# Hybrid decoder trunk: one merged order per tile and layer, gate and up as separate steps, scores two units ahead, sample attention in small pieces

## The chip, the cores and the metric

The kernel runs on one Trainium2 chip, on 8 cores at once. Each core takes one prompt sequence (2048 tokens plus 16 meta tokens) and 16 of the 128 sample sequences (4 new tokens each); all weights are read by every core. The metric is the device time in microseconds of the slowest core.

## What is computed

Four layers, each with a mixer and a feed-forward, and an RMS norm before and after each:

```python
for l in range(DEPTH):                      # 4
    hn = rms_norm(x, pre_mix_norm[l])
    z = hn @ w_in[l]                        # 1024 -> 512 q, 128 k, 128 v, 512 xb, 512 gate
    q, k, v, xb, gate = split(z)
    o_att = attention(rope(q), rope(k), v)  # window 128, sinks; samples use 128 cached keys
    h = rg_lru(conv4(xb)); o_lru = h * gelu(gate)
    merged = concat(rms_norm(o_att), rms_norm(o_lru))
    x = x + rms_norm(merged @ w_out[l], post_mix_norm[l])
    hf = rms_norm(x, pre_ffn_norm[l])
    f = (silu(hf @ w_gate[l]) * (hf @ w_up[l])) @ w_down[l]     # d_ff = 2816
    x = x + rms_norm(f, post_ffn_norm[l])
```

Outputs are y for prompt and samples, and the last keys, values, recurrent states and convolution inputs of each layer.

## The kernel before

**Tiling.** Activations lie transposed (features on partitions, tokens on the free axis), so every projection is a chain of 8 (or 11) matmuls of 128x128 weights by up to 512 tokens into one PSUM bank. Tokens are cut into four tiles of 512; tile 0 also carries 64 sample tokens and 16 meta tokens (80 columns, a second piece `si` of each step). Tiles 0 and 1 go through all four layers in turns, then tiles 2 and 3; x, act and F1 have room for two tiles.

**Order by plan.** The class `Plan` writes one list of steps by hand; each engine's program walks the list and issues what it has in that step, with semaphore waits. So each engine's queue is in order, and the list sets what stands behind what. `merge` takes several lists of (cost, step) and always takes the next step from the list that has used the smallest share of its total cost. `build` goes through 16 slots (tile, layer). In slot i the mixer of tile m and the feed-forward of tile f (the one of the slot before) are laid beside each other in three merges: the head (xb and gate projections and the first query/key groups) with `lag`, the chain post1 to pre2 of f; then `body` (recurrence, the other queries and keys, sample attention, attention) with the whole feed-forward `ff`; then the output projection `out` with `tail`, the chain post2 to pre of f for its next layer. After the last slot stands the last feed-forward alone.

**A chain** (`post_pre_list`) is, for each of 8 chunks of 128 features: VectorE scales the chunk into one of two buffers tmpa (`nap`, line 1131), GpSimd adds it to x (line 1350), ScalarE squares x (line 947), TensorE adds the squares up by a matmul with ones (line 772). Then ScalarE takes Ln and Exp for rstd (lines 957, 959; `nrs`), and VectorE scales the 8 chunks into act (line 1125).

**Feed-forward.** A step `gu` is a gate and an up projection (line 759) for each piece of the tile; ScalarE takes Tanh (line 1092), VectorE two products (1290, 1296). After 11 of them come 8 down products (line 906), twice. Banks 0 to 3 are a ring for all of these; 4 and 5 serve scores and recurrence gates, 7 values and mixer norms, 6 feed-forward norms.

**Attention** works on units (128 queries, one of two key heads): scores (line 811), Exp (1045), mask (1224), values (828, 830), Ln and Exp of the denominator (1061, 1063), product (1241). Scores run one unit ahead. `attn` is an output norm in one step, directly behind values. **Samples** (`smp_new`, four `smp_grp`, `smp_end`): a group loads cached keys and values of 4 sequences (`kc_load`, lines 1438, 1441), transposes keys (850), copies (1070), scores (862), Exp (1075), mask (1258), values (875), all in one step, before the prompt's units.

**Weights.** GpSimd issues all weight loads (line 1347) into a ring of 8 slots, 6 ahead (`weight`); each waits for the matmuls that used the slot before. 89 loads per tile and layer. **x** of tiles 2 and 3 is loaded by SyncE (`x_in`) once all of y of the tile before is written (`y_out`).

## Time and profile before

| | us |
|---|---|
| median of 3 runs | 4405.29 (4352.42 to 4660.49) |
| profiled run | 4318.36 |
| its span, slowest core | 4317.3 |
| spans of the 8 cores | 4285.0 to 4317.3 |
| TensorE busy in the span | 3422.4 |
| VectorE, ScalarE, GpSimd busy | 2006.6, 2090.7, 1667.7 |

The page gives busy shares of the whole span. The windows view gives them for a stretch, with the clock granted to TensorE (1.00 is 2.4 GHz, 0.50 is 1.2 GHz). One passage of a tile through one layer shows there as a stretch from one output projection to the next; the 16 of them and the last feed-forward are 17 passes. The trace used is that of core 2, the slowest.

### The profile page before, as it was taken

To read this page: it belongs to the slowest core of one execution; us is meant where nothing else is said; L and a number is where in the kernel's file an instruction comes from. 1 tells how busy PE (TensorE), PEld (TensorE's weight loads), DVE (VectorE), ACT (ScalarE), POOL (GpSimd) and SP (SyncE) were. 2 spreads that over 40 slices of the span, in tenths; PEclk is the share of its full clock that TensorE was granted. 3 is DMA by queue.
4 is the path that set the end of the run, shared out by engine and by line. 5 is a ranking of instruction groups with operands and counts; after the bars stand their busy time and mean duration, and the time that the engine had idled before them with its cause. 6 is when DMAs were issued, how large, how long until landed. Compare 5 with 4: busy or idle time off the path is not lost.

```text
span 4317.3 us, 62491 instructions; the slowest of 8 cores (4285.0 to 4317.3 us)
## 1 busy us (share of the span) xinstructions
PE 3422.4 (79%) x17909; PEld 1522.6 (35%) x18248; DVE 2006.6 (46%) x3604; ACT 2090.7 (48%) x3581; POOL 1667.7 (39%) x2419
## 2 busy tenths in 40 slices
PE   5379776788777797867976869898888888888877
PEld 2134333344332343323432324343333333333333
DVE  3344453444543544534444434545455464545442
ACT  4444554545454455545444534545454555555531
POOL 3234253242541433424423334343535253534432
PEclk9579988999898898989998989999999999999988
DMA  7158467676475684664756847676767768685866
GB/s 133 19 89 129 69 93 96 96 102 105 69 109 75 104 130 65 103 88 68 114 83 124 132 100 127 101 131 96 124 102 119 116 103 129 97 140 90 136 100 121
DMA packets 285686, 445.72 MB, mean 103 GB/s; under 512 B 87600, under 2 KB 90160, under 8 KB 285232
## 3 DMA queue, kind: packets, MB, share of 16 engines
q0 software_dynamic: 231840, 405.04, 61.5%
q1 hardware_dynamic: 53520, 36.66, 3.5%
q8 instruction: 165, 2.70, 0.3%
q14 instruction: 161, 1.32, 0.1%
HBM read 836.16 MB, written 18.51 MB: 198 GB/s over the span
## 4 chain that ended last, share of the span: by engine, by line
PE 54%; DVE 13%; ACT 11%; issue 10%; POOL 6%; DMA 5%; SPq 1%; DVEq 0%; ACTq 0%; POOLq 0%; another core or an unknown queue 0%
PE P L759 30%; PE P L906 13%; DVE tmpa L1131 4%; POOL x L1350 4%; PE P L895 4%; DVE act L1125 3%; PE P L772 2%; ACT sq L947 2%; ACT L1061 1%; DMA wsl<-w_gate_u 1%; PE P L828 1%; ACT arena L1061 1%; DVE arena L1241 1%; DMA wsl<-w_up_u 1%; ACT L1092 1%
## 5 line engine op out<-in xcount | busy, mean ns | idle before, releaser
L759 PE MATMUL P<-act,wsl 128*128 128x512 bf16 (+1 forms) x10020 | 2060.0, 360 | 186.6 <-DVE act L1125 73.1
L759 PEld LDWEIGHTS P<-act,wsl 128*128 128x128 bf16 x10240 | 901.3, 102 | 1268.4 <-issue 447.2
L906 PE MATMUL P<-H,wsl 128*128 128x512 bf16 (+1 forms) x3448 | 672.8, 348 | 6.5 <-issue 2.1
L1350 POOL TENSOR_TENSOR x<-x,tmpa 128x512 f32<-128x512 f32 (+1 forms) x320 | 381.9, 1202 | 411.9 <-DVE tmpa L1131 369.0
L1290 DVE SCALAR_TENSOR_TENSOR tmpf<-tmpf,P 128x512 f32<-128x512 f32 (+1 forms) x440 | 260.9, 593 | 496.7 <-ACT tmpf L1092 496.3
L772 PE MATMUL P<-sq,ones 128*128 128x512 bf16 (+1 forms) x699 | 229.0, 361 | 317.6 <-ACT sq L947 313.1
L1092 ACT ACTIVATE tmpf<-P 128x512 f32<-128x512 f32 (+1 forms) x440 | 229.4, 525 | 515.2 <-PE P L759 490.5
L906 PEld LDWEIGHTS P<-H,wsl 128*128 128x128 bf16 x3520 | 300.0, 99 | 330.5 <-issue 28.7
L1296 DVE TENSOR_TENSOR H<-P,tmpf 128x512 bf16<-128x512 f32 (+1 forms) x440 | 264.7, 602 | 107.7 <-PE P L759 78.9
L1347 POOL DMA_DIRECT2D wsl<-w_down_u x256 | 138.3, 542 | 411.2 <-PE P L759 408.8
L895 PE MATMUL P<-act,wsl 128*128 128x512 bf16 (+1 forms) x1255 | 279.4, 374 | 14.4 <-DVE act L1139 6.5
L947 ACT ACTIVATE sq<-x 128x512 bf16<-128x512 f32 (+1 forms) x320 | 173.4, 556 | 235.6 <-POOL x L1350 136.1
L1347 POOL DMA_DIRECT2D wsl<-w_gate_u x352 | 198.1, 563 | 228.1 <-PE P L759 215.3
L1347 POOL DMA_DIRECT2D wsl<-w_in_u x336 | 186.3, 558 | 223.8 <-PE P L759 163.3
L1092 ACT ACT_TABLE_LOAD x133 | 170.6, 1283 | 184.9 <-PE P L759 183.1
L1347 POOL DMA_DIRECT2D wsl<-w_up_u x352 | 192.4, 547 | 159.4 <-PE P L759 137.8
L1201 DVE TENSOR_TENSOR tmpa<-P,rope_sb 128x512 f32<-128x512 f32 (+1 forms) x120 | 70.6, 595 | 353.5 <-PE P L759 350.2
L772 PEld LDWEIGHTS P<-sq,ones 128*128 128x128 bf16 x720 | 68.3, 98 | 463.2 <-issue 430.5
L947 ACT ACTIVATE sq<-F 128x512 bf16<-128x512 f32 (+1 forms) x400 | 209.0, 547 | 46.1 <-DVE F L1303 17.7
L1387 POOL TENSOR_TENSOR arena<-arena 128x512 f32<-128x512 f32 (+1 forms) x80 | 86.4, 1081 | 363.3 <-DVE arena L1172 363.3
L1241 DVE TENSOR_TENSOR arena<-P,arena 64x256 f32<-64x256 f32 (+1 forms) x272 | 109.7, 403 | 221.4 <-ACT arena L1063 219.4
L1131 DVE SCALAR_TENSOR_TENSOR tmpa<-F,prm_sb,rstd_mw 128x512 f32<-128x512 f32 x128 | 161.3, 1292 | 70.0 <-POOL x L1350 64.0
(147 smaller groups left out, 3730.5 us busy)
## 6 DMA issues: line engine op xcount, KB each, us to landing
wsl<-w_gate_u POOLq DMA_DIRECT2D x352, 256.0 KB, 5.7
wsl<-w_up_u POOLq DMA_DIRECT2D x352, 256.0 KB, 6.3
wsl<-w_down_u POOLq DMA_DIRECT2D x256, 352.0 KB, 6.9
wsl<-w_in_u POOLq DMA_DIRECT2D x336, 256.0 KB, 5.4
wsl<-w_out_u POOLq DMA_DIRECT2D x128, 256.0 KB, 4.0
yT<-x SPq DMA_DIRECT2D x32, 256.0 KB, 4.9
x<-xT_in SPq DMA_DIRECT2D x24, 256.0 KB, 5.5
rope_sb<-rope SPq DMA_DIRECT2D x12, 512.0 KB, 6.8
```

The lines of the kernel that those rows point to most:

```text
L759: ins = mm(P[bank.bank][:, 0:n], lhsT=w[:, kc, :], rhs=act[:, kc, XC(s)], start=(kc == 0), stop=(kc == 7))
L772: mm(P[bank][:, 0:n], lhsT=ones[:], rhs=sq[bank, s.u[1] % 3][:, 0:n], start=(s.c == 0), stop=(s.c == nch - 1)).then_inc(S["ss"].h, S["ss"] ...
L895: ins = mm(P[s.bank.bank][:, 0:n], lhsT=w[:, kc, :], rhs=act[:, kc, XC(s)], start=(kc == 0), stop=(kc == 7))
L906: ins = mm(P[s.bank.bank][:, 0:n], lhsT=w[:, kc, :], rhs=H[:, kc, s.lo:s.hi], start=(kc == 0), stop=(kc == 10))
L947: fn(sq[bank, u % 3][:, 0:n], src, AF.Square).then_inc(S["sq"].h, S["sq"].tick(*s.u))
L1092: fn(tmpf[s.tb % 2][:, 0:n], P[s.bank.bank][:, 0:n], AF.Tanh, scale=0.5).then_inc(S["ft"].h, S["ft"].tick(s.tb))
L1131: stt(tmpa[s.ta % 2][:, 0:n], F1[:, c, FC(s)], prm[:, l, gcol + c:gcol + c + 1], rs, ALU.mult, ALU.mult).then_inc(S["ta"].h, S["ta"].tick( ...
L1241: ins = tt(oTt[ps, 2 * g:2 * g + 2, 0:nq], pvv[:, half, :, 0:nq], dvv[:, half, :, 0:nq], ALU.mult)
L1290: stt(tf, tf, 1.0, P[s.bank.bank][:, 0:n], ALU.add, ALU.mult).then_inc(S["sg"].h, S["sg"].tick(s.tb))
L1296: ins = tt(H[:, c, lo:hi], P[s.bank2.bank][:, 0:n], tf, ALU.mult)
L1347: nc.gpsimd.dma_start(out=wsl[i % NRING][:, 0:nk * 128], in_=src.rearrange("p k n -> p (k n)")).then_inc(sg.h, sg.tick(i))
L1350: tt(x[:, c, XC(s)], x[:, c, XC(s)], tmpa[s.ta % 2][:, 0:n], ALU.add).then_inc(S["res"].h, S["res"].tick(s.nn, c))
```

## The change

- `build` makes one merge per slot: the mixer list of m now holds the chain post2 to pre that feeds m (`chain[i]`), head, recurrence, queries and keys, attention, carry, output projection and the chain post1 to pre2; the other list is the feed-forward of f. Costs are rewritten (a projection in the mixer list costs nearly nothing).
- `gu` becomes two steps, `gg` (gate) and `gu` (up), per piece of the tile.
- Scores run two units ahead. The attention norm becomes two steps (`att_sq`, `att_fin`), behind the next scores, on a ring bank, with two sqa buffers.
- Sample attention becomes 18 small steps and a norm, laid evenly between the prompt's steps, on ring banks and in arena space of its own; keys are loaded after the transpose and values after the value products.
- One rstd buffer of each kind instead of two.
- In a chain the sum follows three chunks behind instead of two.
- In the last layer the sum x + tmpa goes to F1, each chunk of y is written from there as soon as it is there, and the chunk of x of tile t+2 is loaded right behind; a semaphore for each chunk.

The core of the diff (the costs of other lists are changed in the same way):

```diff
+RS_NUM = {"fw": 1, "mw": 1, "fn": 1, "mn": 1, "a": 1}
...
     def post_pre_list(self, post, pre, t, l, lpre, st_post, bank):
...
+            f = 1.0 if si == len(subs_of(t)) - 1 else 0.3
...
-                out.append((1.2, lambda c=c, si=si: self.nap(post, st_post[si]["nn"], t, l, si, c)))
+                out.append((1.3 * f, lambda c=c, si=si: self.nap(post, st_post[si]["nn"], t, l, si, c)))
...
-                if pre is not None and c >= 2:
-                    out.append((0.2, lambda c=c, mm=mm: mm(c - 2)))
+                if pre is not None and c >= 3:
+                    out.append((0.0, lambda c=c, mm=mm: mm(c - 3)))
...
+                out.append((2.0 * f, lambda si=si, st=st: self.nrs(pre, st["nn"], t, lpre, si, 8, bank, st[7])))
                 for c in range(8):
-                    out.append((0.8, lambda c=c, si=si, st=st: self.nap(pre, st["nn"], t, lpre, si, c)))
+                    out.append((0.9 * f, lambda c=c, si=si, st=st: self.nap(pre, st["nn"], t, lpre, si, c)))
...
-            out.append((1.8, xb))
+            out.append((0.1, xb))
...
-            out.append((3.6, qk))
+            out.append((0.2, qk))
...
     def att_list(self, t, l):
...
+        out = [(1.2, lambda: scores(0))]
+        if len(units) > 1:
+            out.append((1.2, lambda: scores(1)))
         pend = []
         for i in range(len(units)):
-            if i + 1 < len(units):
-                out.append((1.4, lambda i=i: scores(i + 1)))
-            out.append((1.4, lambda i=i: values(i)))
+            if i + 2 < len(units):
+                out.append((1.4, lambda i=i: scores(i + 2)))
             if pend:
-                out.append((2.0, lambda p=pend.pop(0): att_norm(p)))
+                out.append(pend.pop(0))
+            out.append((1.8, lambda i=i: values(i)))
             if units[i][5]:
-                pend.append(i)
+                pend += norm_list(i)
+        out += pend
+        return self.beside(out, self.sample_list(l)) if t == 0 else out
...
+        return [(0.7, sq), (1.6, fin)]
...
+        out = [(0.2, lambda: self.add("smp_load", l=l, g=0)), (0.5, new), (1.0, lambda: tr(0))]
         for g in range(4):
-            out.append((3.0, lambda g=g: grp(g)))
-        out.append((4.0, end))
-        return out
+            out.append((1.0, lambda g=g: sc(g)))
+            if g < 3:
+                out.append((1.0, lambda g=g: tr(g + 1)))
+            out.append((0.8, lambda g=g: pv(g)))
+        out += [(1.0, end), (1.0, fin)]
+        return out + self.att_norm_list(0, l, 0, 0, NSMP, 3, lambda: None)
...
+                for si, (lo, hi) in enumerate(subs):
+                    f = 1.75 if hi - lo > 128 else 0.35
+                    out.append((f, lambda si=si, gate=gate: gate(si)))
+                    out.append((f, lambda si=si, up=up: up(si)))
...
+        chain = {0: self.pre_list("pre", 0, 0, 6), 1: self.pre_list("pre", 1, 0, 6)}
...
+            if i in chain:
+                mix += chain[i]
             if m is not None:
                 t, l = m
+                mix += self.head_list(t, l)
+                lru = self.lru_lists(t, l)
                 qk = self.qk_list(t, l)
-                self.merge(self.head_list(t, l) + qk[:3], lag)
...
+                mix += self.lru_norm_list(t, l) + self.att_list(t, l)
+                mix.append((0.1, lambda t=t, l=l: self.add("carry", t=t, l=l)))
                 out, osts = self.out_list(t, l)
+                mix += out + self.post_pre_list("post1", "pre2", t, l, l, osts, 7)
...
+                ff, sts = self.ffn_list(ft, fl)
+                if fl < DEPTH - 1:
+                    chain[i + 1] = self.post_pre_list("post2", "pre", ft, fl, fl + 1, sts, 6)
                 else:
+                    chain[i + 1] = self.post_pre_list("post2", None, ft, fl, None, sts, 6)
...
-            self.merge(out, tail)
-            if m is not None:
-                lag = self.post_pre_list("post1", "pre2", t, l, l, osts, 7)
+            self.merge(mix, ff)
+        self.merge(chain[len(slots) + 1])
...
+                elif s.kind == "smp_tr" and s.g < 3:
                     q.wait_ge(S["str"], S["str"].at(l, s.g))
+                    k_load(s.g + 1, l)
+                elif s.kind == "smp_pv" and s.g < 3:
                     q.wait_ge(S["spv"], S["spv"].at(l, s.g))
-                    kc_load(s.g + 1, l)
+                    v_load(s.g + 1, l)
...
+                elif s.kind == "nap" and s.item[0] == "post2" and l == DEPTH - 1:
+                    c, n = s.c, s.hi - s.lo
+                    q.wait_ge(S["res"], S["res"].at(s.nn, c))
...
+                        dma(out=yT[c, :, NSMP + 512 * t:NSMP + 512 * t + 512], in_=F1[:, c, o:o + 512]).then_inc(S["d_y"].h, S["d_y"].tick(t, c))
+                        if t < 2:
+                            sg = S["d_xc%d" % c]
+                            col0 = TA + 512 * t
+                            dma(out=x[:, c, XO[t]:XO[t] + 512], in_=xT_in[c, :, col0:col0 + 512]).then_inc(sg.h, sg.tick(t + 2, c))
```

## Rows read from the trace of the kernel before

**Rows 1.** The page, part 1: busy time of each engine, share, instructions.

```profile
PE 3422.4 (79%) x17909; PEld 1522.6 (35%) x18248; DVE 2006.6 (46%) x3604; ACT 2090.7 (48%) x3581; POOL 1667.7 (39%) x2419
```

**Rows 2.** Windows, one per pass: stretch, length, busy time (instructions), clock, DMA, GB/s.

```profile
0.00:256.00 256.00, 122.23 (x758) 57.40 (x769) 88.11 (x228) 116.36 (x238) 69.89 (x122) 0.71 0.47 74
256.00:528.00 272.00, 225.86 (x1436) 107.59 (x1460) 130.13 (x257) 130.23 (x248) 100.75 (x151) 0.93 0.66 103
528.00:838.00 310.00, 233.16 (x1280) 104.63 (x1303) 138.05 (x291) 155.80 (x284) 119.90 (x180) 0.88 0.67 93
838.00:1111.00 273.00, 227.56 (x1433) 108.35 (x1459) 131.03 (x259) 130.62 (x250) 100.38 (x151) 0.92 0.65 97
...
1999.00:2300.00 301.00, 223.81 (x1425) 107.17 (x1451) 129.71 (x251) 129.11 (x241) 103.36 (x154) 0.89 0.59 102
2300.00:2559.00 259.00, 201.45 (x886) 84.63 (x901) 116.36 (x175) 118.75 (x183) 97.24 (x133) 0.89 0.67 115
...
3247.00:3475.00 228.00, 195.84 (x882) 83.01 (x897) 115.41 (x175) 119.32 (x182) 97.20 (x133) 0.96 0.70 113
```

**Rows 3.** Windows inside a pass of tile 2 or 3.

```profile
3220.00:3290.00 70.00, 54.45 (x217) 21.28 (x220) 42.83 (x50) 35.42 (x58) 40.73 (x45) 0.93 0.57 89
3290.00:3395.00 105.00, 98.20 (x475) 44.46 (x482) 48.17 (x72) 51.44 (x73) 48.12 (x71) 1.00 0.86 139
3395.00:3453.00 58.00, 46.35 (x207) 18.22 (x209) 26.83 (x60) 35.00 (x58) 8.88 (x18) 0.91 0.55 90
...
3333.00:3360.00 27.00, 26.89 (x135) 12.69 (x136) 5.25 (x7) 10.98 (x16) 13.95 (x19) 1.00 1.03 178
```

**Rows 4.** Timeline of a chain: start, length, engine, line, operation [idle before].

```profile
3247.74 4.05 DVE L1125 SCALAR_TENSOR_TENSOR act<-x,prm_sb,rstd_fw 128x512 bf16<-128x512 f32 x6
...
3252.61 1.64 POOL L1350 TENSOR_TENSOR x<-x,tmpa 128x512 f32<-128x512 f32 x1 [9.05 <-DVE tmpa L1131]
...
3254.35 2.94 DVE L1131 SCALAR_TENSOR_TENSOR tmpa<-F,prm_sb,rstd_mw 128x512 f32<-128x512 f32 x2 [1.23 <-POOL x L1350]
...
3258.52 2.94 DVE L1131 SCALAR_TENSOR_TENSOR tmpa<-F,prm_sb,rstd_mw 128x512 f32<-128x512 f32 x2 [1.23 <-POOL x L1350]
```

**Rows 5.** Waits (us in total, times, longest), and the window of the first reload.

```profile
ACT sq L947 <- DMA x<-xT_in: 85.9, 3, 37.4
...
2253.00:2293.00 40.00, 2.29 (x7) 0.51 (x6) 6.52 (x7) 2.63 (x5) 11.38 (x12) 0.56 0.61 164
```

**Rows 6.** Sample groups: windows; DMA issues of 680 to 750, us to landing.

```profile
687.00:745.00 58.00, 29.73 (x213) 13.99 (x216) 15.80 (x38) 15.37 (x27) 14.45 (x23) 0.80 0.75 86
...
130.00:186.00 56.00, 14.04 (x159) 9.11 (x158) 16.28 (x40) 17.98 (x34) 16.56 (x20) 0.50 0.28 24
...
wsl<-w_up_u POOLq DMA_DIRECT2D x8, 256.0 KB, 9.3
...
arena<-cache_k POOLq DMA_DIRECT2D x4, 128.0 KB, 4.3
```

**Rows 7.** Windows at the end of the program.

```profile
4148.00:4170.00 22.00, 5.38 (x13) 1.12 (x11) 11.12 (x11) 8.55 (x14) 16.73 (x15) 0.59 0.59 139
...
4293.00:4317.00 24.00, 0.17 (x1) 0.00 (x0) 8.40 (x8) 2.60 (x3) 11.41 (x8) 0.55 0.23 87
```

**Rows 8.** Groups by line, ScalarE: count, busy us, mean ns, idle before it.

```profile
L1092 ACT ACT_TABLE_LOAD x133 | 170.6, 1283 | 184.9 <-PE P L759 183.1
L1023 ACT ACT_TABLE_LOAD x80 | 102.6, 1283 | 18.4 <-DVE arena L1166 17.8
...
L1061 ACT ACT_TABLE_LOAD x60 | 77.0, 1283 | 50.6 <-PE P L830 50.0
```

**Rows 9.** The page: part 5, VectorE beside a gate and up; part 6, landing.

```profile
L1290 DVE SCALAR_TENSOR_TENSOR tmpf<-tmpf,P 128x512 f32<-128x512 f32 (+1 forms) x440 | 260.9, 593 | 496.7 <-ACT tmpf L1092 496.3
...
L1296 DVE TENSOR_TENSOR H<-P,tmpf 128x512 bf16<-128x512 f32 (+1 forms) x440 | 264.7, 602 | 107.7 <-PE P L759 78.9
...
wsl<-w_gate_u POOLq DMA_DIRECT2D x352, 256.0 KB, 5.7
```

More of the change, by code:

```diff
@@ L232, in post_pre_list @@
         out = []
-        nsub = len(subs_of(t))
-        sts = []
-        for si in range(nsub):
+        for si in range(len(subs_of(t))):
             st = {}
-            sts.append(st)
+            f = 1.0 if si == len(subs_of(t)) - 1 else 0.3
             def sq(c, si=si, st=st):
@@ L680, in build_once @@
         for kind, wide in (("fw", 512), ("mw", 512), ("fn", 80), ("mn", 80), ("a", 128)):
-            for i in range(2):
+            for i in range(RS_NUM[kind]):
                 rstd[kind, i] = sb("rstd_%s%d" % (kind, i), [128, wide])
```

412 lines of the change are left out of this document (202 added, 210 removed).

## Prediction, made before the changed kernel ran

> **What bounds the kernel now.** I read the page first [rows 1]: TensorE is busy 79% of the span, ScalarE 48%, VectorE 46%, GpSimd 39%. No engine is full; TensorE comes nearest, and 895 us of its span are idle. The reader should next see where. I cut the span at the end of each output projection into 17 passes (one per tile and layer, and a last one with the final feed-forward alone) and took the windows [rows 2]. There are four kinds: the first pass (256 us, nothing beside it), passes of tile 0 (310 us), of tile 1 (272 us) and of tiles 2 and 3 (228 us), plus two that are long by a reload (301 and 259 us). A pass loses time twice: TensorE is idle (32 us of 228, 45 us of 273, 77 us of 310), and its clock is granted at 1.2 instead of 2.4 GHz for a while. A mean of 0.96 over 228 us is 18 us at the lower level, which costs about 7 us; 0.92 over 273 us costs 17; 0.88 over 310 us about 27. Taking idle and clock away leaves the work at full clock: 188 us (tiles 2, 3), 210 us (tile 1), 206 us (tile 0). This floor doesn't change: the same matmuls are issued.
>
> Inside a late pass [rows 3] the merged stretch 3290 to 3395 has TensorE at 94% and full clock. The losses lie in the two stretches that are merged otherwise: the norm chains around the output projection (3220 to 3290: 54 of 70 us busy) and attention (3395 to 3453: 46 of 58 us, clock 0.91). The chain of waits in the first is the norm chain of [rows 4]: VectorE scales a chunk into one of two buffers, GpSimd adds it to x. One VectorE pair starts at 3254.35 and the next at 3258.52, so 2.1 us per chunk; eight chunks are 17 us, the sum and rstd about 3, eight closing scalings 0.68 us each 5: 25 us, twice per pass.
>
> **The change part by part.**
>
> *One merge per pass.* Today the feed-forward covers only the middle; chains get 8 groups of the output projection or 14 of the head. Now every piece of the mixer list (chain, head, recurrence, attention, output, chain) stands against feed-forward pieces. By the costs in the new lists a late pass has 99.9 in the mixer list and 118.8 in the feed-forward list; a chain costs 21.3, or 21% of the feed-forward. That is 528 matmuls at 0.20 us (135 in 26.89 us, [rows 3]) = 106 us, so a chain gets 23 us of cover, and attention (34.4) gets 36 us beside its own matmuls. The chain needs 25 us, and VectorE now has some 6 gate and up pairs in between, 1.2 us each [rows 9]: 25 to 32 us against 23 plus 2 of sums. I take 5 us lost per chain, 10 per pass (bounds 0 and 14), for 15 idle now plus clock. Attention: scores two units ahead take exponential and mask off the wait; I leave 5 of its 12 idle us. For late weights and the recurrence, where GpSimd stands in its queue, 4 us, for the clock 3. A late pass becomes 188 + 22 = 210 us (bounds 198 and 222). Seven fill 2559 to 4148, 1589 us: now 1470, minus 119.
>
> *Tile 1.* 210 + 25 = 235 us: the partner is tile 0 with its extra 80 columns. Passes 256 to 528 gives 235 for 272.
>
> *Sample pieces* (four times, tile 0). Today four groups run as blocks: 687 to 745 has TensorE 30 of 58 us busy at clock 0.80 [rows 6]. Each group waits in place on transpose, copy, scores, exponential, mask, and only then is the next cache load issued. Now 18 small steps are spread over attention, and keys are loaded as soon as the transpose is done. One wait can stay: the key load of group g+1 is issued after transpose g and used two steps on, about 7 us later. It lands in 4.3 us when the queue is empty but weights beside it take 9.3 [rows 6], and TensorE, in order, waits for it: bounds 0 and 5 us, I take 4, three times. Behind that transpose wait all gates and scores, and behind the value loads on GpSimd's queue the next weights. So tile 0: 206 + two chains 10 + two small-column chains 4 + attention 7 + these loads 12 + clock 8 + rest 5 = 252 us (bounds 228 and 285). Three passes of tile 0 and two of tile 1 fill 528 to 1999, 1471 us: now 3 x 252 + 2 x 235 = 1226, minus 245.
>
> *Output and reload of x.* Today SyncE waits for all eight chunks, writes y, waits for it, loads x: 2253 to 2293 holds 2.3 us of TensorE work, and ScalarE waits 85.9 us in three waits for x, the longest 37.4 [rows 5]. Now y is built in F, each chunk written and reloaded alone while the chain runs. A landing of some 6 us lies under seven squares; I leave 2 us. SyncE has 8 to 16 more issues in its queue behind waits for adds, with nothing late behind them. Pass 1999 to 2300 goes from 301 to 237, pass 2300 to 2559 from 259 to 212: minus 111, of which some 70 is the reload.
>
> *First and last pass.* In the first nothing is merged. Sample blocks take 56 us there with 14 busy [rows 6]; beside the prompt's attention some 30 vanish. But the post chain that ran beside the next head now stands at the end with no cover: 25 us and the small columns 6, with a boundary wait of 5. I take 256 to 262 (bounds 235 and 285). At the end, the bare chain 4148 to 4170 (5.4 us busy) moves beside a feed-forward: minus 22; the last chain 4293 to 4317 stays, y per chunk saves 1 [rows 7]. 169 becomes 146.
>
> *Edits at no cost*: one rstd buffer instead of two (its next user comes a whole chain later in queue order; the cover is the sums between, and if it were gone, 1.3 us per norm), the larger arena, ring banks for norms and sample pieces (four banks, each user 1.7 us of TensorE apart, 7 us for a release; a late one holds the next gate).
>
> *ScalarE's tables.* Ln, Sqrt and Gelu need a load when they follow Tanh, and Tanh one when it follows them: 133 loads ahead of the gates' Tanh, 80 ahead of the recurrence's root, 60 ahead of the values' Ln, 1.28 us each [rows 8]. Today an attention norm follows its values directly and shares the load; now a gate can fall between. Added loads: at least none, at most two for each of 72 norms and some for chains, near 300. I take 100: 128 us on an engine idle half the time, hidden except in attention, and counted in the 5 and 7 us. The Trainium skill (ScalarE: Activation LUTs, Rules for kernel authors) speaks against this edit: it asks to group functions by table set and finish one before the next, and What ACT_TABLE_LOAD costs puts a switch at 2.66 us with its drain. The rows show 1.28 us; by the page's figure the 100 would take an estimated 266 us of ScalarE, still not full over the whole.
>
> **The sum.** 262 + 235 + 1226 + 237 + 212 + 1470 + 146 = 3788 us, against the span of 4317. Around the span lies 1 us (4318.36 profiled). The other runs shown stand higher than the profiled one, 4352 the lowest and 4405 the median, 0.8% to 2%; so I put the time to be measured 1% above the sum: 3830 us, 11% under the profiled run and 13% under the median.
>
> **Rivals.**
> - *ScalarE's switches set the pace in attention.* If 300 loads come, each 1.28 us plus a gap of 0.1, and half are on the path, that is about 200 us more: 4030. For it: gates and Ln alternate at about one gate per 2.9 of mixer cost, and ScalarE is 60% busy in that window. Against: much of attention lies beside down products, which have no Tanh.
> - *Stalls only move.* If the in-order pair VectorE/GpSimd holds the chains to what they are now and the passes stay at 222, only reload, sample gap and end pay: 4317 - 70 - 3 x 33 - 22 = 4126. For it: the alternation of [rows 4] is untouched, and VectorE gets gates in between. The shared port of the Trainium skill (SBUF — State Buffer, SBUF: two separate sides), one engine blocking the other for a whole instruction, would stretch it. The trace agrees: two scalings beside adds take 2.94 us where six closing ones take 4.05.
> - *Slower: weights come late.* Loads are asked 6 ahead, so a unit can't be used faster than landing time / 6. Now 5.7 us at the median [rows 9], 9.3 beside cache loads [rows 6], and 1424 units (89 per tile and layer, 16 times) in 4317 us is 3.0 us each. If denser demand and a blocked GpSimd lifted issue to use above 18 us, the kernel would be slower than before; at 20 us 1424 x 3.33 = 4740. Against: at 1.03 of the DMA engines' share TensorE still ran at 99.6% [rows 3]. It decides from 18 us on.
>
> **How the numbers follow.** Forecast 0.62 (its own range 3690 to 3960), switches 0.17, stalls move 0.13, weights late 0.05, and 0.03 for other losses. The first two are faster by over 2%; of "stalls move" about half could slide to within 2% when the first pass and tile 0 also take their upper bounds. About 2% is what a measurement of this kernel can tell from no change. Faster 0.87, same 0.07, slower 0.06. The range, 3690 to 4120, takes in the two nearer rivals.
>
> **What would show it.** Right: windows of late passes near 210 us with clock over 0.97, no stretch of 20 us with TensorE under 40% except in the first and last pass, the wait for x gone, no bare chain before the last feed-forward. Wrong: late passes at 220 or more; over 250 table loads ahead of the gates' Tanh; long waits of TensorE on cache_k or on weights; a first pass beyond 285 us.

## The result, and the profile after

The changed kernel takes 4381.6 us (median of 8 runs, 4379 to 4549; the three above 4500 have one die at a lower clock, and such runs are left out of every comparison below). Its ratio to the kernel before, run beside it, is 1.0104 with a 95% interval of 1.007 to 1.0137: 1% slower, which is within the 2% that count here as no change. The forecast was 3830 us with a range of 3690 to 4120, so the gain of 11% did not come.

The page of the changed kernel: the span, part 1, one row of part 5 and one of part 6.

```profile
span 4379.5 us, 63007 instructions; the slowest of 8 cores (4348.4 to 4379.5 us)
PE 3492.2 (80%) x18248; PEld 1533.7 (35%) x18248; DVE 2033.4 (46%) x3596; ACT 2350.8 (54%) x3777; POOL 1668.0 (38%) x2419
...
L801 PE MATMUL P<-sq,ones 128*128 128x512 bf16 (+1 forms) x720 | 244.1, 365 | 367.4 <-ACT sq L976 361.9
...
wsl<-w_gate_u POOLq DMA_DIRECT2D x352, 256.0 KB, 4.9
```

Against [rows 1] VectorE and GpSimd are unchanged, and ScalarE has 260 us more to do in 196 more instructions. Weights land a little sooner than in [rows 9] (4.9 against 5.7 us). Late weights are no large part of the loss: over the eight cores TensorE's waits for them add up to 35 to 73 us, where they were 10 to 26.

Windows, one per pass as in [rows 2], of core 1 (passes 2, 3 and 4, then 8 and 9, a late pass, the last one):

```profile
225.00:471.00 246.00, 194.88 (x1198) 89.36 (x1196) 111.89 (x211) 134.16 (x228) 84.16 (x126) 0.90 0.59 90
471.00:786.00 315.00, 245.10 (x1456) 112.58 (x1455) 145.50 (x319) 176.02 (x315) 121.13 (x187) 0.88 0.62 93
786.00:1053.00 267.00, 218.57 (x1330) 100.48 (x1329) 131.86 (x232) 145.35 (x244) 99.11 (x142) 0.94 0.61 99
...
1976.00:2249.00 273.00, 224.08 (x1334) 102.26 (x1333) 131.74 (x232) 145.95 (x244) 99.09 (x142) 0.93 0.57 89
2249.00:2513.00 264.00, 215.71 (x1021) 92.37 (x1019) 119.60 (x194) 139.28 (x206) 103.04 (x145) 0.90 0.70 118
...
3243.00:3482.00 239.00, 199.57 (x901) 84.09 (x900) 116.92 (x175) 137.05 (x196) 97.22 (x134) 0.95 0.68 108
...
4206.00:4379.00 173.00, 147.38 (x668) 65.23 (x666) 71.89 (x96) 45.30 (x69) 66.20 (x88) 0.94 0.77 136
```

The start gained (first two passes 471 for 528). Pass 8 is shorter (273 for 301) because it no longer holds a reload: with the chain post2 at the head of the next slot, the chunks of x are asked for at 2302 and at 2551 us, in passes 9 and 10. Passes 8 to 10 together take 788 us for 790. The late passes lost: 239 us where [rows 2] has 228, with ScalarE at 137 us in 196 instructions where it had 119 in 182. Inside the late pass (the norm chains, the middle, attention; 222 of its 239 us), beside [rows 3]:

```profile
3243.00:3305.00 62.00, 53.37 (x224) 22.35 (x223) 37.76 (x45) 29.16 (x43) 31.86 (x37) 0.94 0.62 100
3305.00:3400.00 95.00, 76.71 (x363) 33.76 (x361) 47.63 (x62) 48.69 (x71) 48.80 (x65) 0.96 0.75 124
3400.00:3465.00 65.00, 53.24 (x245) 21.01 (x246) 28.78 (x66) 51.95 (x72) 12.34 (x25) 0.94 0.61 91
```

The chains' stretch got better (86% busy for 78%), the middle worse (81% for 94%), and in attention ScalarE is busy 52 of 65 us. What it does there is in the timeline of ScalarE in that stretch:

```profile
3418.74 1.28 ACT L1122 ACT_TABLE_LOAD   x1
3420.03 0.60 ACT L1122 ACTIVATE tmpf<-P 128x512 f32<-128x512 f32 x1
3420.53 1.08 ACT L1075 ACTIVATE arena<-P 128x512 bf16<-128x512 f32 x2
3421.63 1.28 ACT L1005 ACT_TABLE_LOAD   x1
3422.92 0.37 ACT L1005 ACTIVATE rstd_a<-P,epsc 128x128 f32<-128x128 f32 x1
3423.38 0.31 ACT L1007 ACTIVATE rstd_a<-rstd_a 128x128 f32<-128x128 f32 x1
3423.71 1.28 ACT L1122 ACT_TABLE_LOAD   x1
3425.00 0.60 ACT L1122 ACTIVATE tmpf<-P 128x512 f32<-128x512 f32 x1
3425.61 1.28 ACT L1089 ACT_TABLE_LOAD   x1
```

A gate's Tanh (L1122) falls between the Ln of a norm (L1005) and that of the values (L1089); each costs a load of its own. In the attention stretches of both kernels, 3395 to 3453 of before first, ScalarE's loads are

```profile
L1092 ACT ACT_TABLE_LOAD x3 | 3.8, 1283 | 2.3 <-PE P L759 2.2
L1061 ACT ACT_TABLE_LOAD x3 | 3.8, 1283 | 1.8 <-PE P L830 1.8
```

```profile
L1122 ACT ACT_TABLE_LOAD x9 | 11.5, 1283 | 1.7 <-PE P L788 1.6
L1089 ACT ACT_TABLE_LOAD x6 | 7.7, 1283 | 0.1
L1005 ACT ACT_TABLE_LOAD x3 | 3.8, 1283 | 0.1
```

so 12 of the 13 loads that a late pass gained (33 for 20) stand in attention, with next to no idle time before them. Groups by line of ScalarE, beside [rows 8]:

```profile
L1122 ACT ACT_TABLE_LOAD x219 | 281.0, 1283 | 128.7 <-PE P L788 125.8
L1089 ACT ACT_TABLE_LOAD x85 | 109.1, 1283 | 6.4 <-PE P L859 4.7
...
L986 ACT ACT_TABLE_LOAD x60 | 77.0, 1283 | 23.8 <-PE P L801 22.5
L1005 ACT ACT_TABLE_LOAD x49 | 62.9, 1283 | 4.5 <-PE P L806 3.8
```

All groups together are 550 loads where the kernel before has 354. The idle time before them is what tells most: before, the loads ahead of the gates had 184.9 us of idle time in front of them (133 of them), now 128.7 for 219. The slack in which a load costs nothing has shrunk while the loads grew. TensorE, for its part, waits 361.9 us for the norms' squares where it waited 313.1.

### The profile page after: what moved, and what is told of

Its sections match the earlier page's. It is cut to its first block, busy times and chain, and to the rows that moved or that the text cites. A ratio compares the mean times of both kernels' runs of the same rounds, so it can differ in the third digit from the quotient of the medians.

```text
span 4379.5 us, 63007 instructions; the slowest of 8 cores (4348.4 to 4379.5 us)
## 1 busy us (share of the span) xinstructions
PE 3492.2 (80%) x18248; PEld 1533.7 (35%) x18248; DVE 2033.4 (46%) x3596; ACT 2350.8 (54%) x3777; POOL 1668.0 (38%) x2419
## 4 chain that ended last, share of the span: by engine, by line
PE 50%; ACT 15%; DVE 12%; issue 12%; POOL 6%; DMA 3%; DVEq 0%; ACTq 0%; SPq 0%; POOLq 0%
PE P L788 27%; PE P L934 11%; PE P L923 5%; POOL x L1386 3%; ACT L1122 3%; DVE tmpa L1163 3%; PE P L801 2%; DVE arena L1194 2%; ACT tmpf L1122 2%; ACT L1089 2%; ACT sq L976 1%; DVE act L1157 1%; POOL arena L1423 1%; DMA x<-xT_in 1%; ACT L1005 1%
## 5 line engine op out<-in xcount | busy, mean ns | idle before, releaser
L788 PEld LDWEIGHTS P<-act,wsl 128*128 128x128 bf16 x10240 | 889.4, 102 | 1211.1 <-issue 395.7
L934 PE MATMUL P<-H,wsl 128*128 128x512 bf16 (+1 forms) x3520 | 751.4, 370 | 53.3 <-DVE H L1331 29.3
L801 PE MATMUL P<-sq,ones 128*128 128x512 bf16 (+1 forms) x720 | 244.1, 365 | 367.4 <-ACT sq L976 361.9
L934 PEld LDWEIGHTS P<-H,wsl 128*128 128x128 bf16 x3520 | 310.8, 104 | 438.5 <-issue 173.0
L1386 POOL TENSOR_TENSOR x<-x,tmpa 128x512 f32<-128x512 f32 (+1 forms) x280 | 315.5, 1134 | 377.2 <-DVE tmpa L1163 362.6
L1122 ACT ACTIVATE tmpf<-P 128x512 f32<-128x512 f32 (+1 forms) x440 | 227.3, 524 | 249.0 <-PE P L788 243.3
L1122 ACT ACT_TABLE_LOAD x219 | 281.0, 1283 | 128.7 <-PE P L788 125.8
L1194 DVE SCALAR_TENSOR_TENSOR arena<-F,prm_sb,arena 128x512 f32<-128x512 f32 (+1 forms) x240 | 228.5, 952 | 23.0 <-ACT arena L1032 5.2
L1382 POOL DMA_DIRECT2D wsl<-w_out_u x128 | 68.0, 531 | 345.8 <-PE P L788 279.0
L1338 DVE TENSOR_TENSOR F<-P,F 128x512 f32<-128x512 f32 (+1 forms) x160 | 94.9, 596 | 180.1 <-PE P L934 180.1
## 6 DMA issues: line engine op xcount, KB each, us to landing
x<-xT_in SPq DMA_DIRECT2D x24, 256.0 KB, 14.1
```

What stands on the lines that cost most here:

```text
L788: ins = mm(P[bank.bank][:, 0:n], lhsT=w[:, kc, :], rhs=act[:, kc, XC(s)], start=(kc == 0), stop=(kc == 7))
L801: mm(P[bank][:, 0:n], lhsT=ones[:], rhs=sq[bank, s.u[1] % 3][:, 0:n], start=(s.c == 0), stop=(s.c == nch - 1)).then_inc(S["ss"].h, S["ss"] ...
L934: ins = mm(P[s.bank.bank][:, 0:n], lhsT=w[:, kc, :], rhs=H[:, kc, s.lo:s.hi], start=(kc == 0), stop=(kc == 10))
L1122: fn(tmpf[s.tb % 2][:, 0:n], P[s.bank.bank][:, 0:n], AF.Tanh, scale=0.5).then_inc(S["ft"].h, S["ft"].tick(s.tb))
L1194: stt(uu[:, p0:n], F1[:, XB0 + c, xl - 3 + j:xl - 3 + j + npr], cw[j], uu[:, p0:n], ALU.mult, ALU.add).then_inc(S["cv"].h, S["cv"].tick(k, j))
L1382: nc.gpsimd.dma_start(out=wsl[i % NRING][:, 0:nk * 128], in_=src.rearrange("p k n -> p (k n)")).then_inc(sg.h, sg.tick(i))
```

## The experiments

Four questions: does one of the parts do harm by itself, is TensorE or the order of the lists the floor, what do the table loads cost, and what is each small part worth. "Before" in these comparisons runs beside each on the same chip (4314 to 4342 us).

### Three merges per pass kept, all other edits made

The costs of head, queries and keys, values, recurrence and output go back to those of before with it.

```diff
-            self.merge(mix, ff)
+                self.merge(self.head_list(t, l) + qk[:3], lag)
+            self.merge(body, ff)
+            self.merge(out, tail)
+                lag = self.post_pre_list("post1", "pre2", t, l, l, osts, 7)
...
```

> The changed kernel with one part undone: the old order of three merges per slot (head beside the chain post1 to pre2 of the other tile, recurrence and attention beside the feed-forward, output projection beside the chain post2 to pre of the other tile), with the old costs of head, recurrence and output; gate and up as two steps, scores two ahead, split attention norm, spread sample pieces and the reload by chunks stay. Theory 1 (the mixer list of a slot is now one serial path that holds both chains, which before ran beside the other tile's head or output projection): the late passes go back to about 228 us and the early gains stay, 4200 us or less. Theory 2 (ScalarE's table switches set the pace): the switches stay, 4330 to 4400 us. Theory 3 (gate and up as separate steps or the spread sample pieces are what costs): 4350 us or more.

Measured 4128.0 us (4124 to 4145), ratio 0.957 (0.954 to 0.960). Of the kernels that leave nothing out none is clearly faster; it is 4.3% under the kernel before and 5.8% under the changed one. So the small edits together gain, and the single merge gives it all back. The first theory's number (4200 us or less) is met; the second took for granted that the switches stay, and they fell from 550 to 409. It has 409 loads; two groups of them, and the windows of a tile 0 pass and a late pass (core 0):

```profile
L1134 ACT ACT_TABLE_LOAD x148 | 189.9, 1283 | 106.4 <-PE P L800 104.5
...
L1101 ACT ACT_TABLE_LOAD x67 | 86.0, 1283 | 22.7 <-PE P L871 20.7
```

```profile
1053.00:1342.00 289.00, 231.91 (x1279) 103.98 (x1303) 136.55 (x289) 160.31 (x288) 117.10 (x176) 0.89 0.64 100
3071.00:3297.00 226.00, 198.18 (x884) 84.29 (x900) 114.07 (x175) 122.44 (x185) 98.33 (x133) 0.95 0.70 113
```

### The reload alone, in the kernel before

```diff
+                    to = F1[:, c, FC(s)] if s.item[0] == "post2" and l == DEPTH - 1 else x[:, c, XC(s)]
...
-                    if t >= 2:
-                        q.wait_ge(S["d_y"], S["d_y"].at(t - 2))
```

> The kernel before with one part of the change alone: y built in F, each chunk written at once and the chunk of x of tile t+2 loaded right behind it. All theories: the two stretches without TensorE work (2253 to 2293 and 2518 to 2551 in the kernel before) shrink from 40 and 33 us to under 10, so 4250 us on a core that took 4317, 1.5% less. If the pre chain of the new tile then waits as long on something else, less than 30 us.

Measured 4268 to 4288 us, ratio 0.991 (0.988 to 0.993); by the lengths of the passes 42 us (4275 for 4317). The two reload passes are 275 and 242 us for 301 and 259. ScalarE's wait for x (us, times, longest) went only from 85.9 [rows 5] to

```profile
ACT sq L946 <- DMA x<-xT_in: 44.2, 13, 16.9
```

The three long stops became 13 shorter ones; in the changed kernel they are 14 with 55.3 us. The landings of the chunks in the changed kernel, first and second reload (issues of 2250 to 2520 and of 2513 to 2620):

```profile
x<-xT_in SPq DMA_DIRECT2D x8, 256.0 KB, 11.3
```

```profile
x<-xT_in SPq DMA_DIRECT2D x8, 256.0 KB, 9.7
```

In the kernel of this experiment they are 5.3 and 7.5 us, and in the kernel before, asked for in one block, 5.5 and 4.0. I had put 6, and hoped for 70 us.

### Costs and structure apart

Costs of before in the single merge, new costs in three merges, and new costs in two merges (but for the output projection's, which is the old one): one with everything up to attention, one with output projection and chains. One line of the first stands for all costs (head, queries and keys, values and recurrence change in the same way):

```diff
-        return self.with_sums(group, "post1", t, l, 7, sts, 0.1), sts
+        return self.with_sums(group, "post1", t, l, 7, sts, 1.8), sts
...
```

> The changed kernel, one merge per slot kept, with the costs of the kernel before for head, queries and keys, recurrence, its norm and the output projection. It tells the costs apart from the structure. Theory 1 (the serial mixer list of one merge): both chains are still in the serial path, so a late pass stays within 8 us of the changed kernel's 241 and the whole between 4290 and 4400 us. Theory 4 (only the costs were bad: the recurrence got too little cover): late passes near 228 us or less, the whole under 4200 us, as with three merges.

> The variant with three merges (4128 us) with the costs of the changed kernel in all lists. If structure is all that matters, within 30 us of 4128. If the low costs starve recurrence of cover, 4200 us or more. In one merge the low costs were better than the old ones (4380 against 4531), so they may be here too: 4100 or less.

> The changed kernel with two merges per slot: head, recurrence, attention beside the feed-forward, then the output projection and the chain post1 to pre2 beside the chain post2 to pre of the other tile. One chain is out of the mixer list, the other still in the serial path, and no feed-forward covers either. Theory 1 (serial path): the path is shorter than the changed kernel's by one chain (25 us) but the chains now share VectorE and GpSimd; a late pass between the two, 225 to 240 us, the whole 4150 to 4350 us. If cover by the feed-forward is what counts for a chain, slower than the changed kernel's 4380.

Old costs in one merge: 4530.9 us, ratio 1.048 (1.0455 to 1.0505). Two merges: 4287 to 4318 us, 0.996 (0.994 to 0.999); for new costs in three merges there are 4181.4 and 4191.1 us and no interval, 53 to 63 us above 4128. So the low costs help the single merge alone, which is 150 us worse without them (I had put it within 4290 to 4400). With equal costs, then, one merge takes 4380 and three take 4181 to 4191: this is the cleanest measure of the single merge, 190 to 200 us. In three merges the new costs bring 458 loads, 49 more; at the 1.04 to 1.27 us per added load found below that is an estimated 51 to 62 us, as much as is lost. The waits of TensorE for squares sort these kernels otherwise than their table loads do: 291 us with three merges (core 0), 362 in the changed kernel, 444 with old costs, 434 with two merges, while the loads are 409, 550, 501 and 424. The number of loads is therefore not the whole cause. Two merges has almost as few loads as three and is still 4% slower.

### Most of the feed-forward's matmuls taken out

```diff
+                mm(P[bank.bank][:, 0:n], lhsT=w[:, 7, :], rhs=act[:, 7, XC(s)], start=True, stop=True)
...
+                    ins = mm(P[s.bank.bank][:, 0:n], lhsT=w[:, 10, :], rhs=H[:, 10, s.lo:s.hi], start=True, stop=True)
```

> The kernel before with the same cut: one matmul of the 8 or 11 in each gate, up and down group, most of the feed-forward's product left out. Theory 1: here the chains stand beside other mixer work, so the serial path of a pass is shorter by the cover of one or two chains (20 to 50 us): a late pass of 228 us falls to 150 to 185 us, clearly below the changed kernel's with the same cut. If both cut kernels have the same late pass within 5 us, theory 1 falls.

> The changed kernel with only one matmul of the 8 or 11 in each gate, up and down group: most of the feed-forward's product is left out, so TensorE has some 100 us less to do per pass; every other engine's work, every wait and every load stay. Theory 1 (serial mixer list): a late pass of 241 us falls little, to 200 us or more, so the whole stays above 3600 us. If TensorE's own work were the bound, a pass would fall by about 100 us, to 140. Theory 2 (ScalarE): the attention stretch keeps its 65 us, the others fall.

Measured 3918.6 and 4082.9 us. A late pass of each, before first:

```profile
2965.00:3167.00 202.00, 123.20 (x435) 41.49 (x432) 114.36 (x176) 118.52 (x182) 97.19 (x133) 0.70 0.80 128
```

```profile
3017.00:3243.00 226.00, 124.69 (x436) 41.07 (x435) 118.42 (x176) 136.84 (x197) 97.45 (x134) 0.65 0.71 115
```

With half of a late pass's matmuls gone (435 for 886) the kernel before wins only 27 us of 229 there, and the changed one 13 of 239. Neither gets shorter in step with TensorE's work; part of what went is paid back by the clock, granted at 0.70 and 0.65 for 0.96 and 0.95, and other waits take over. They are not the same ones: in these windows TensorE waits 28 us for weights in the kernel before and 2 in the changed one, and 10 against 37 us for the norms' squares. The gap between the two kernels grew from 62 to 164 us. At this point I took the single in-order list itself as the cause. The next cut tells that theory from the table loads.

### All table loads taken out

Functions that need another table than Exp are replaced by Tanh, which shares Exp's (2 loads are left in each kernel), so norms, denominators, the recurrence's root and the gate come out wrong; counts, shapes and waits stay. Sqrt, Gelu_apprx_tanh and the other Ln change as the line shown.

```diff
-                    fn(slot, P[bank][:, 0:n], AF.Ln, bias=eps).then_inc(S["nln"].h, S["nln"].tick(s.nn))
+                    fn(slot, P[bank][:, 0:n], AF.Tanh, scale=1e-6, bias=one1[:]).then_inc(S["nln"].h, S["nln"].tick(s.nn))
...
```

> The kernel before with the same replacement (norms, denominators, the root and the gate function are computed wrongly), no table load left. 354 loads were 454 us of ScalarE. If only added switches hurt the changed kernel, this one gains under 100 us; if switches in the serial path cost in both, 100 to 250 us.

> The changed kernel with every Ln, Sqrt and Gelu replaced by Tanh, with other scales (norms, softmax denominators, the recurrence's root and the gate function are computed wrongly), so that no table load is left; every instruction else stays. It measures the price of the switches. Theory 2 (ScalarE's switches set the pace): 549 loads of 1.28 us were 704 us of ScalarE; 250 us faster or more, 4130 or less. Theory 1 (serial path): loads in the path count too, some 20 per pass, so 100 to 300 us faster, but no more than the kernel before gains by the same cut plus 100 us.

> The variant with three merges with every Ln, Sqrt and Gelu replaced by Tanh with other scales (norms, denominators, the root and the gate function are computed wrongly), no table load left. With the same cut the changed kernel took 4074 us and the kernel before 4216. Theory 1 (one merge has the longer serial path also without switches): 3950 or less, over 100 us under 4074. Theory 2 alone (only the switches spoil the one merge): within 30 us of 4074, or above it.

| kernel | loads | us with them | without | difference |
|---|---|---|---|---|
| before | 354 | 4318.4 | 4215.8 | 102.6 |
| changed | 550 | 4380.5 | 4074.5 | 306.0 |
| three merges | 409 | 4128.0 | 4001.3 | 126.7 |

Each kernel without loads has one time only. By the median of the eight cores in place of the slowest, the three differences are 121, 322 and 138 us, so some 20 us either way for each; the 196 loads that the change adds come to 201 us that way. Without loads the change would have been worth 141 us. The 196 loads that it adds cost 203 us (306.0 - 102.6), 1.04 us each; against three merges the 141 extra ones cost 179 us, 1.27 each, the whole 1.28 us of a load. Three merges without loads had been expected at 3950 or less if the longer list was to blame, and within 30 us of 4074 if only the switches were; 4001 lies between, so both have a part. The 354 old ones cost 0.29 us each, because they lie in idle time. The Trainium skill (ScalarE: Activation LUTs, What ACT_TABLE_LOAD costs) charges a switch with the load plus a drain of 1.38 us. The timeline above shows no such drain: the load at 3423.71 comes 0.02 us after the Exp's end and the Tanh starts at its end, and neither price per load reaches beyond 1.28.

Tile 0 and late passes without loads, of before, changed and three merges:

```profile
1092.00:1400.00 308.00, 251.28 (x1307) 108.03 (x1305) 140.04 (x292) 117.17 (x255) 120.57 (x180) 0.81 0.64 92
3183.00:3399.00 216.00, 194.40 (x904) 82.95 (x902) 115.45 (x176) 93.67 (x162) 97.41 (x133) 0.98 0.74 121
```

```profile
1009.00:1297.00 288.00, 232.67 (x1410) 108.52 (x1435) 146.98 (x317) 120.52 (x271) 121.39 (x188) 0.91 0.63 96
3031.00:3250.00 219.00, 194.19 (x888) 84.02 (x904) 117.42 (x176) 94.31 (x163) 97.20 (x134) 0.96 0.75 119
```

```profile
1038.00:1296.00 258.00, 221.21 (x1303) 100.98 (x1303) 137.57 (x289) 113.88 (x251) 117.11 (x176) 0.94 0.73 113
2972.00:3190.00 218.00, 195.67 (x899) 83.33 (x899) 114.61 (x175) 92.71 (x162) 98.02 (x133) 0.96 0.73 118
```

The late passes are equal to 3 us. ScalarE's instruction counts give the loads per late pass, 20, 33 and 23 (for the changed one, 196 - 163). So of the 11 us by which the changed late pass is longer than before (239 for 228), at most 3 are left without the loads; merging chains and attention with products gained nothing there. In the other passes the order does matter, in both directions. Passes 3 to 7 (528 to 1999 of before) take 1452, 1382 and 1307 us in the three kernels: three merges are ahead of one merge by 75 us there with no load at all. Around the reload (passes 8 to 10) they are ahead by 42 (716 for 758). In the first two they are behind by 54 (512 for 458). These are the slowest cores, and single passes carry their clock: the 308 us above have 0.81, where the cores 4 to 6 of the same run take 294 to 299 at 0.87 to 0.89. Four or five other cores of each run give 1415 to 1432, 1371 to 1386 and 1296 to 1308 us for passes 3 to 7, so the 75 us hold, and 488 to 491 against 451 to 460 for the first two; so the 54 are rather 35, and the 42 around the reload rather 20. TensorE's waits for squares are 312, 321 and 278 us without loads: of the 49 us by which the change had raised them, 9 are left (16 by the mean of the cores).

### Both cuts

The two edits above together.

> The kernel before with both cuts (no table load, norms, denominators, root and gate function computed wrongly; most of the feed-forward's product left out). Loads cost it 8 us per late pass with all of TensorE's work, so 203 becomes 185 to 195. Theory 1: 15 to 25 us under the changed kernel with the same cuts; theory 2: within 5 us of it.

> The changed kernel with both cuts: no table load (Ln, Sqrt and Gelu replaced by Tanh, norms, denominators, root and gate function computed wrongly) and one matmul of the 8 or 11 in each gate, up and down group (most of the feed-forward's product left out). It shows the path of a late pass without TensorE's work and without switches. With the loads this path was 227 us, in the kernel before 203. Theory 1 (serial mixer list, switches apart): it stays 15 to 25 us above the kernel before with the same cuts. Theory 2 (the 24 us were switches): within 5 us of it, near 190.

Measured 3725.5 and 3663.4 us. Late passes, before and changed:

```profile
2813.00:3005.00 192.00, 118.19 (x428) 41.05 (x434) 115.28 (x176) 92.90 (x163) 97.48 (x133) 0.74 0.84 134
```

```profile
2731.00:2926.00 195.00, 123.80 (x436) 41.44 (x435) 116.28 (x176) 92.89 (x163) 97.43 (x134) 0.67 0.83 133
```

The gap of 164 us that I had taken for the in-order list is -62 us once the loads are gone, and 24 us of a late pass are 3. But the two late passes are not held by the same thing. TensorE's waits in them, before first:

```profile
PE P L767 <- DMA wsl<-w_gate_u: 11.9, 8, 4.0
PE P L767 <- DMA wsl<-w_up_u: 10.9, 11, 1.7
PE P L779 <- ACT sq L954: 9.9, 11, 1.6
```

```profile
PE P L808 <- ACT sq L983: 33.0, 22, 4.4
```

The kernel before waits some 34 us for weights there, the changed one 4.5, and for squares it is the other way round. So the 3 us do not show two equal paths: a longer path of the one list can hide behind the other kernel's weights. That the loads alone make the late passes longer rests on the kernels with all their feed-forward work, 219 and 216 us above, and for those my theory falls.

### The reciprocal moved from ScalarE to VectorE

If the loads are the price, fewer should help. The Ln and Exp that invert the softmax sums become one VectorE instruction, in the changed kernel and with three merges.

```diff
-                    fn(dv, sv, AF.Ln).then_inc(S["dln"].h, S["dln"].tick(k))
-                    fn(dv, dv, AF.Exp, scale=-1.0).then_inc(S["den"].h, S["den"].tick(k))
...
+                    nc.vector.reciprocal(dv, sv).then_inc(S["den"].h, S["den"].tick(k))
```

> The changed kernel with the softmax denominators of the prompt's attention inverted by VectorE (one reciprocal, 64 partitions by 512) in place of ScalarE's Ln and Exp. It takes away the 85 table loads ahead of the values' Ln and most of those with which the gates' Tanh comes back, and 136 x 1.2 us of ScalarE, the result staying right. Theory 2 (switches in the attention stretch, 97% busy there): 100 to 200 us faster than the changed kernel, 4180 to 4280 us. Theory 1 alone (serial path): one hand-over less per unit, 20 to 60 us faster. If the reciprocal takes VectorE over 3 us each, slower.

> The variant with three merges (4128 us) with the same reciprocal. It has 67 loads ahead of the values' Ln, and attention is a smaller part of its loss: 30 to 100 us faster, 4030 to 4100 us, faster than all kernels so far if theories 1 and 2 hold side by side.

Loads fell to 414 and 299, and both got slower: 4460 to 4474 us, ratio 1.032 (1.026 to 1.038), and 4265 and 4291, 0.989 (0.982 to 0.996). The expectation of a gain was wrong; its last condition, over 3 us for each, is what came. (It has ScalarE 97% busy in attention; the trace gives 80%, and 91% in the 40 us from 3415.) The page of the first, part 5:

```profile
L1265 DVE RECIPROCAL arena<-P 64x512 f32<-64x512 f32 (+1 forms) x136 | 434.4, 3194 | 59.1 <-PE P L859 55.9
```

One takes 3.19 us where the product of a 128x512 tile takes 0.59 [rows 9], and it stands in VectorE's queue ahead of norms and gates. 136 of them are 434 us on VectorE. ScalarE is 330 us less busy for it (2021 for 2351), 175 of them loads (136 x 1.28) and the rest the Ln and Exp themselves; that did not pay. The edit changes two things at once, so it says nothing against the price of a load.

### The small parts, each undone with three merges

In the third diff the norm of a unit is one item again and stands directly behind values.

```diff
-        return self.beside(out, self.sample_list(l)) if t == 0 else out
+        return self.sample_list(l) + out if t == 0 else out
```

> The variant with three merges (4128 us), with the sample pieces again all ahead of the prompt's attention, as small steps with their early key loads. If the spreading is what pays in the passes of tile 0 (310 us before, 290 in the variant), they go back to 305 to 310 and the first pass from 227 towards 250: 4128 + 3 x 17 + 20 = 4200 us. If the early key load or something else pays, within 15 us of 4128.

```diff
-                    out.append((f, lambda si=si, gate=gate: gate(si)))
-                    out.append((f, lambda si=si, up=up: up(si)))
+                out.append((3.5, lambda gate=gate, up=up: [(gate(si), up(si)) for si in range(len(subs))]))
```

> The variant with three merges (4128 us), with gate and up in one item of the feed-forward list again. If the finer steps fill gaps in recurrence and attention: 20 to 60 us slower. If they only add switches of ScalarE's tables: up to 30 us faster.

```diff
+            out.append((1.8, lambda i=i: values(i)))
...
-                pend += norm_list(i)
+                (c0, sq), (c1, fin) = norm_list(i)
+                pend.append((c0 + c1, lambda sq=sq, fin=fin: (sq(), fin())))
```

> The variant with three merges (4128 us), with both steps of the attention norm in one item directly behind the values again, so that it shares their table for Ln. ScalarE: some 30 to 60 fewer table loads, 40 to 75 us less busy. If ScalarE sets the pace in attention: 20 to 50 us faster. If the wait of TensorE on squares and products comes back (117 us in 34 waits in the kernel before), as much slower; the two may cancel.

```diff
-            if i + 2 < len(units):
-                out.append((1.4, lambda i=i: scores(i + 2)))
+            if i + 1 < len(units):
+                out.append((1.4, lambda i=i: scores(i + 1)))
```

> The variant with three merges (4128 us) with scores one unit ahead, as before. If the second unit ahead is what takes the wait on exponential and mask off the values: 20 to 50 us slower. If this wait was hidden by feed-forward pieces anyway: within 10 us.

| undone | us | ratio to before | against 4128 (0.957) |
|---|---|---|---|
| nothing | 4128.0 | 0.957 (0.954 to 0.960) | |
| sample steps spread | 4175 to 4181 | 0.966 (0.964 to 0.969) | 40 to 50 us worse |
| gate and up as two items | 4128.8 (one run) | no interval | not told apart |
| attention norm split | 4164 to 4170 | 0.964 (0.962 to 0.966) | 30 to 40 us worse |
| scores two ahead | 4096 to 4152 | 0.952 (0.943 to 0.961) | not told apart |

Spreading the sample steps shows where it should: first pass 247 us without it for 227, tile 0 passes 300 for 287. Undoing the norm's split was to save 30 to 60 loads and adds 6 (415 for 409), an estimated 8 us at 1.28; the rest of its price must lie in waits, which was not taken apart. Gate and up as two items and scores two ahead bring nothing that can be measured here. With the gate alone as an item Tanh is free to fall anywhere, but with the attention's list kept apart from the chains this adds only 16 loads (409 for 393).

## Why the prediction was wrong, step by step

The lengths of the groups of passes as the prediction had them, us (spans of the slowest core, of core 0 for three merges; each kernel is cut at its own passes):

| passes | before | predicted | changed | changed, no loads | three merges |
|---|---|---|---|---|---|
| first two | 528 | 497 | 471 | 458 | 496 |
| next five (tiles 0, 1) | 1471 | 1226 | 1505 | 1382 | 1397 |
| passes 8 and 9 | 560 | 449 | 537 | 517 | 509 |
| seven late | 1589 | 1470 | 1693 | 1549 | 1553 |
| last | 169 | 146 | 173 | 168 | 164 |
| sum | 4317 | 3788 | 4379 | 4074 | 4119 |

Two steps failed. The changed kernel stands 591 us above the predicted sum. The added loads are 203 of them, and they decide the verdict, as without them it would take an estimated 4177 us (4380.5 - 203.4), 3% less than before. The other 388 are idle time and low clock that the merge was to take away and did not, the 103 us of the old loads among them: with no load at all the changed kernel still stands 286 us above the sum.

- **"I take 100: 128 us on an engine idle half the time, hidden except in attention."** This step took the gain away. The loads added are 196, and they cost 203 us against the kernel before, where the sum held nothing for them beyond the 5 and 7 us of attention. The mean over the span hid it: ScalarE was at 48% over the whole and is at 54%, but in attention [rows 3] had it at 60% already and it is now at 80%, and there 12 of a late pass's 13 added loads fall. Hiding has to be read where the instructions will stand, and the added ones stand in a chain of PSUM, Ln, Exp, product.
- **Late passes at 210 us, 188 + 22.** Measured 237 to 251. Without any load they are 218 (the first, which holds the second reload, 241), so the terms for chains, attention, weights and clock (10 + 5 + 4 + 3) should have been 30 even then, and the kernel before without loads has the same 218. This is the other step that failed, "a chain gets 23 us of cover" and loses 5: matmul time laid beside the chains did not shorten them, and TensorE is idle for 39 of 239 us (25 of 219 without loads) where the sum had 19.
- **Tile 0 at 252 and tile 1 at 235.** Measured 313 to 315 and 267 to 268 (295 on this core where one wait for a gate weight took 16.8 us). Without loads tile 0 is at 288. The other 36 us are not theirs. "I take 5 us lost per chain" was too low here as well; which of the waits in those passes makes up the 75 us between one merge and three was not taken apart.
- **Reload, minus 70.** Direction right, 42 us measured alone in the kernel before. In the changed kernel passes 8 to 10, which hold both reloads, take 788 us for 790 (659 predicted). The step "a landing of some 6 us lies under seven squares" failed: the chunks took 11.3 and 9.7 us, and ScalarE still waits 55 us for them.
- **First two passes.** Predicted 497, measured 471: better. I had put the first post chain into the first pass; by the cut at the output projection it stands at the head of the second (225 and 246 us for 262 and 235). It has no cover there, as its window shows, so the 26 us came from elsewhere in the two passes:

```profile
225.00:250.00 25.00, 6.58 (x25) 2.21 (x22) 11.80 (x24) 9.94 (x28) 11.22 (x14) 0.62 0.33 51
```

- **Last pass, 146.** The bare chain is gone as predicted: TensorE's idle time there fell from 44 (169 - 125.4 busy) to 26 us (173 - 147.4). The pass isn't shorter as it took over 22 us of products from the one before.
- **The sign "over 250 loads ahead of the gates' Tanh"** was too coarse. They are 219, below it, while all lines together rose by 196. The sign "late passes at 220 or more" was met.
- **The rivals.** "Switches set the pace" had the mechanism and the size (about 200 us, 203 measured), but set it on a base of 3830 that was not there. "Stalls only move" gave 4126, and an estimated 4177 is what the changed kernel would take without its added loads. Both came true together, as far as sizes tell: 4126 + 203 = 4329, against 4380.5. I had given them chances as if one excluded the other, and no chance to both, which is how 0.87 came to stand on faster. "Weights come late" did not happen in its size: TensorE's waits for weights rose from 10 to 26 us to 35 to 73, not by hundreds.

What is shown: that the added loads cost about 200 us, that most of the late passes' loss is theirs (all but some 25 us, nearly all of them in the pass with the second reload), and that three merges beat one. Not settled: why the stalls of the chains did not shrink under more matmuls, why one merge is 75 us behind three in passes 3 to 7 with no loads, and why two merges are 4% behind three with nearly the same loads. Without loads TensorE waits some 45 us more for squares and some 20 us more for weights in one merge than in three (means of the cores), where the two kernels are 73 us apart; that points to the chains, but no run separates them.

## What to carry to other kernels

When two in-order lists are merged, count per engine what the new neighbours do to each other (here table switches of ScalarE, 354 to 550) and price the added ones at full length where that engine is already near full locally, not by its mean over the span. Take the cheap edits apart from the large reordering before judging either: here the sample spread, the split attention norm and the reload by chunks were, with the other small edits, worth 4.3% together, and the single merge cost 6% (5% with equal costs). Rivals that act on different resources can come true together, and the sum of two has to be one of the cases.

## What the runs showed of the hardware

- A table load costs what its surroundings leave: 1.28 us each in the trace, 0.29 us of time each for the 354 of the kernel before, 1.04 to 1.27 us for the added ones.
- VectorE's reciprocal of 64x512 fp32 from PSUM took 3.19 us, more than five times a product of twice as many rows (0.59 us).
- Halving TensorE's instructions in a late pass saved 27 of 229 us; the granted clock of that stretch was 0.70 for 0.96, and waits for weights appeared instead. The group of gate and up in the kernel before with that cut, on the page, part 5:

```profile
L767 PE MATMUL P<-act,wsl 128*128 128x512 bf16 (+1 forms) x880 | 377.3, 482 | 539.1 <-DMA wsl<-w_up_u 139.6 <-DMA wsl<-w_gate_u 128.2 <-DVE act L1132 115.2
```

- Chunks of x of 256 KB, asked for one by one beside weight loads, landed in 9.7 and 11.3 us (medians of 8) in the changed kernel, where the weights of the same stretches took 5.1 to 5.8. In the kernel before, asked for in a block at a stretch without TensorE work, they landed in 4.0 and 5.5. A median over the whole program says 14.1 for the changed kernel, as 8 of its 24 loads are those of the start, with 21.5.
